# The pooling tile, Z of the sample and the last sample tiles of a hybrid S5 layer moved

**Trace summary.** The page is one execution under the profiler, slowest core; times in us unless marked ns, Lnnn a source line. Parts: engine busy times, 40 slices in busy tenths (PEclk is TensorE's granted clock), DMA queues, the critical chain, the costliest instruction groups (busy, mean ns, idle before and its releaser), DMA issues.

```text
span 1260.5 us, 20881 instructions; the slowest of 8 cores (1239.4 to 1260.5 us)
## 1 busy us (share of the span) xinstructions
PE 1030.4 (82%) x6666; PEld 525.8 (42%) x6666; DVE 763.6 (61%) x1580; ACT 505.2 (40%) x725; POOL 293.4 (23%) x308
## 2 busy tenths in 40 slices
PE   0397259096889997679998979969999799999996
PEld 0364244065434443344443445424444345444443
DVE  7897589913377889867777110557338842361167
ACT  3376478424342221278882101125215474430000
POOL 2487368701002410000006000002063200033000
PEclk9999669589899999799998978989999998999999
DMA  9895657899977688567543785499946516634524
GB/s 210 186 251 157 126 114 195 186 250 265 167 153 147 108 153 195 125 149 137 119 90 91 166 178 147 82 239 230 180 116 122 113 67 152 133 69 115 100 51 84
DMA packets 90731, 186.53 MB, mean 148 GB/s; under 512 B 48320, under 2 KB 54272, under 8 KB 82176
## 3 DMA queue, kind: packets, MB, share of 16 engines
q0 software_dynamic: 15936, 78.42, 37.0%
q1 hardware_dynamic: 58400, 92.94, 26.7%
q10 hardware_dynamic: 16288, 13.83, 3.4%
HBM read 219.29 MB, written 40.08 MB: 206 GB/s over the span
## 4 chain that ended last, share of the span: by engine, by line
PE 46%; DVE 22%; DMA 12%; issue 9%; ACT 4%; POOL 4%; DVEq 1%; SPq 1%; ACTq 0%; POOLq 0%
PE psum L859 22%; PE psum L1156 10%; PE psum L1145 5%; DVE T1S L1779 4%; DMA RS<-st 3%; DVE T1S L1776 3%; POOL W0R L749 2%; DMA vT<-v 2%; DVE RS L1783 2%; PE psum L853 2%; DVE T2S L1777 2%; DMA Cm<-cmat 2%; DMA s5wS<-u 2%; PE psum L953 2%; PE psum L944 2%
## 5 line engine op out<-in xcount | busy, mean ns | idle before, releaser
L859 PE MATMUL psum<-h2T,wring 128*128 128x512 bf16 x1024 | 224.2, 382 | 6.0 <-ACT h2T L1194 6.0
L1156 PE MATMUL psum<-wring,hid 128*128 128x512 bf16 x768 | 174.4, 390 | 7.0 <-ACT hid L1419 4.7
L859 PEld LDWEIGHTS psum<-h2T,wring 128*128 128x128 bf16 x1024 | 100.5, 98 | 128.9 <-issue 10.4
L1918 DVE TENSOR_TENSOR rl<-psum,gate 128x512 f32<-128x512 f32 x32 | 22.1, 691 | 159.7 <-PE psum L1156 147.0
L1156 PEld LDWEIGHTS psum<-wring,hid 128*128 128x128 bf16 x768 | 76.1, 100 | 102.4 <-issue 17.4
L1432 ACT ACTIVATE rl<-psum,bias 128x512 f32<-128x512 f32 x128 | 87.2, 683 | 68.7 <-PE psum L859 63.2
L714 POOL DMA_DIRECT2D wring<-w x32 | 17.1, 535 | 360.6 <-PE psum L859 235.6
L859 PE MATMUL psum<-hTP,wring 128*128 128x512 bf16 x384 | 88.3, 384 | 1.7 <-ACT ZS L1176 1.4
L1900 DVE TENSOR_TENSOR hid<-rl 128x512 bf16<-128x512 f32 x48 | 41.8, 882 | 58.9 <-ACT rl L1432 58.9
L1072 PE MATMUL psum<-vT,wring 128*128 128x512 bf16 x256 | 57.0, 386 | 12.4 <-DMA vT<-v 12.4
L1779 DVE TENSOR_TENSOR T1S<-T1S,T2S 128x128 f32<-128x128 f32 x128 | 58.2, 454 | 13.4
(11 more groups left out here) (231 smaller groups left out, 1968.1 us busy)
## 6 DMA issues: line engine op xcount, KB each, us to landing
wring<-w POOLq DMA_DIRECT2D x32, 1024.0 KB, 11.3
wring<-w_ada POOLq DMA_DIRECT2D x12, 1024.0 KB, 16.6
xsl<-xin SPq DMA_DIRECT2D x16, 512.0 KB, 10.5
xj<-xin SPq DMA_DIRECT2D x128, 64.0 KB, 2.4
x1s<-xj SPq DMA_DIRECT2D x16, 512.0 KB, 5.2
xf<-x1s SPq DMA_DIRECT2D x16, 512.0 KB, 10.6
yout<-xf SPq DMA_DIRECT2D x124, 64.0 KB, 15.7
wy<-WYb ACTq DMA_DIRECT2D x16, 256.0 KB, 3.7
```

Of the source, the lines that this page charges most:

```text
L859: t = e.matmul(b[:], lhsT=wv[:, k, cols], rhs=rhs[:, k, ts], start=(k == 0), stop=(k == nk - 1))
L1156: t = e.matmul(b[:], lhsT=hid[:, 8 * ks + k, tb * 128:(tb + 1) * 128], rhs=wv[:, k, :], start=(ks == 0 and k == 0), stop=(ks == 3 and k == 7))
```

**Starting point.**

| | before |
|---|---|
| median of 3 runs | 1262.42 us (1260.92 to 1265.06) |
| the profiled execution's own time | 1261.56 us |
| its span on the slowest core (all cores 1239.4 to 1260.5) | 1260.5 us |
| busy: PE, DVE, ACT, POOL | 1030.4, 763.6, 505.2, 293.4 us |
| 130 to 157 us: PE busy, granted clock, DMA engines' busy share | 5.09 us, 0.66, 0.67 |
| 157 to 190 us | 18.84 us, 0.61, 0.54 |
| 208 to 252 us | 15.23 us, 0.68, 0.85 |
| 252 to 297 us | 44.97 us, 0.90, 1.00 |
| 297 to 340 us | 27.44 us, 0.84, 0.97 |

**Task.**

```python
def token_mixer(h, s0_f, s0_b, grid_w, lp):
    z = h @ lp['w_in'] + lp['b_in']
    u_a, u_b, g_a, g_b = ...                         # S5, pooling and two gate parts
    y_f, sf = s5_direction(u_a, s0_f, ..., reverse=False)
    y_b, sb = s5_direction(u_a, s0_b, ..., reverse=True)
    v = jax.nn.gelu(y_f + y_b)
    v = v * jax.nn.sigmoid(v @ lp['w_glu'] + lp['b_glu'])
    ya = v @ lp['w_proj_a']
    yb = pool_mix(u_b, lp['w_pool'], lp['pool_scale'], grid_w) @ lp['w_proj_b']
    merged = jax.nn.sigmoid(g_a) * ya + jax.nn.sigmoid(g_b) * yb
    return merged @ lp['w_out'] + lp['b_out'], sf, sb

def trunk_layer(x, mod, s0_f, s0_b, grid_w, lp):
    h = layer_norm(x) * (1.0 + mod[:, 1]) + mod[:, 0]
    tm, sf, sb = token_mixer(h, s0_f, s0_b, grid_w, lp)
    x = layer_norm(ALPHA * x + mod[:, 2] * tm, ...)
    h2 = layer_norm(x) * (1.0 + mod[:, 4]) + mod[:, 3]
    f = jnp.square(jax.nn.relu(h2 @ lp['w_mlp1'] + ...)) @ lp['w_mlp2'] + ...
    return layer_norm(ALPHA * x + mod[:, 5] * f, ...), sf, sb
```

**Modification.**

- The ring's order of tiles: the pooling tile (ub) comes behind ada 4 and 5 instead of ahead of them. ada 4 and 5 are now loaded after G block 7, ub when the sample's transposes are done, ahead of the gather.
- The last two sample tiles (14, 15) get places of their own in the ring, 24 and 28 KB in, where before they used slots 0 and 1 of the sample's own tiles again. They are loaded with tiles 12 and 13.
- The scan of the prompts needs no T1P; only its fifth chunk waits for the last stores of WZ. Layer norm statistics and scales of the sample move up on VectorE, and ScalarE's norm steps, wy and kept states change places.
- The W0 product 4 stands ahead of the first transposes of the sample.
- Z of the sample has eight input places (five new ones, and three of those of Y again) instead of four. Five are loaded ahead of the first Y, and each Z stands one block behind its Y and ub.
- The store of W0R to DRAM is issued behind the v stores of block 6; the cached state behind the fifth Z. The v loads follow six weight tiles instead of two in GpSimd's queue.

```diff
-NXA = 8
+NXA = 10
-XSLOT = tuple(range(8)) + tuple(range(6)) + (0, 1)
+XSLOT = tuple(range(8)) + tuple(range(6)) + (8, 9)
+XSEM = tuple(range(8)) + tuple(range(8))
...
     t += [(("ua", w), dr.w_ua[w], 4096) for w in range(2)]
+    t += [(("ada", w), dr.w_ada[w], 4096) for w in range(4, 6)]
     t += [((0, "ub"), dr.w_ub[0], 4096)]
-    t += [(("ada", w), dr.w_ada[w], 4096) for w in range(4, 6)]
     for hf in range(2):
...
     WZ = [mp.put("WZ%d" % i, [128, 2, 8, 8, 16], BF16, at(24 + 4 * i)) for i in range(2)]
-    xsl = [mp.put("xsl%d" % i, [128, D], F32, at((32, 36, 40, 44, 112, 116, -8, -4)[i])) for i in range(NXA)]
+    xsl = [mp.put("xsl%d" % i, [128, D], F32, at((32, 36, 40, 44, 112, 116, -8, -4)[i])) for i in range(8)]
+    xsl += [mp.nc.alloc_sbuf_tensor_at("xsl%d" % i, [128, D], F32, offset=wring_at + (4 * i - 8) * KB) for i in range(8, NXA)]
     X1 = mp.put("X1", [128, 8, 8, 16], F32, at(48))
...
-    T1P = mp.put("T1P", [128, 2, 4, 64], F32, at(64))
+    s5z = [mp.put("s5z%d" % i, [128, 3, 8, 128], BF16, at(90 + 6 * i)) for i in range(5)] + s5w[0][0:3]
...
         def load_z(gb):
-            e.wait_ge(*(full_at("Y", 0, 2 * (gb + 4) + 1) if gb < 4 else full_at("Z", 1, 4 * (gb - 4) + 3)))
-            ld(s5w[0][gb % 4][:, 0:2], dr.wz[gb], s5w_in[gb % 4])
-            ld(s5w[0][gb % 4][:, 2], dr.u[1, gb], s5w_in[gb % 4])
+            if gb >= 5:
+                e.wait_ge(*full_at("Y", 0, 2 * (gb - 1) + 1))
+            ld(s5z[gb][:, 0:2], dr.wz[gb], z_inputs(gb)[0])
+            ld(s5z[gb][:, 2], dr.u[1, gb], z_inputs(gb)[0])
...
         e.wait_ge(*full_at("A", 0, 15))
-        for q in range(12, 14):
+        for q in range(12, 16):
             load_x(q)
...
         ld(bub[:], dr.bub.partition_broadcast(128), lam_bub_st_in)
-        e.wait_ge(*full_at("A", 1, 7))
-        for q in range(14, 16):
-            load_x(q)
         e.wait_ge(*free_at("A", 1, 15))
...
             load_y(0, gb)
+        e.wait_ge(*full_at("w0", 0, 15))
+        e.wait_ge(*full_at("A", 1, 15))
+        for gb in range(5):
+            load_z(gb)
         for gb in range(8):
             if gb + 4 < 8:
                 load_y(0, gb + 4)
-            if gb >= 4:
-                load_z(gb - 4)
+            if 5 <= gb + 1 < 8:
+                load_z(gb + 1)
             store_v(0, gb)
-        for gb in range(4, 8):
-            load_z(gb)
-        e.wait_ge(w0_in, 1024)
-        ld(dr.w0, W0R[:], w0_out)
-        e.wait_ge(*full_at("Y", 0, 15))
+            if gb == 6:
+                e.wait_ge(w0_in, 1024)
+                ld(dr.w0, W0R[:], w0_out)
+        e.wait_ge(*full_at("Z", 1, 19))
         ld(RS[:, 0], dr.st0, lam_bub_st_in)
...
             e.wait_ge(v_out[gb % 2], 128 * (gb // 2 + 1))
+            e.wait_ge(*full_at("Z", 1, 4 * (0, 0, 1, 1, 1, 2, 2, 2)[gb] + 3))
             e.dma_start(out=vT[0][:, gb, :], in_=dr.v[0, gb].rearrange("p j n -> p (j n)")).then_inc(v_in_q, 16)
...
             g_block(sub)
+            if sub == 7:
+                load_to(8)
             if sub == 9:
-                load_to(7)
                 e.dma_start(out=bandP[:].rearrange("p a b c -> p (a b c)"), in_=dr.c_bandp).then_inc(identb_band_in, 16)
                 e.dma_start(out=bandS[:].rearrange("p a b -> p (a b)"), in_=dr.c_bands).then_inc(identb_band_in, 16)
                 e.dma_start(out=wpool[:].rearrange("p a b -> p (a b)"), in_=dr.w_pool[0]).then_inc(identb_band_in, 16)
-            if sub == 11:
-                load_to(9)
         e.wait_ge(*free_at("A", 1, 15))
+        load_to(tile_no[0, "ub"] + 1)
         for blk in range(8):
             gather(blk)
-        load_to(tile_no[0, "glu", 1] + 1)
+        load_to(tile_no[0, "pb", 0] + 1)
         for gb in range(8):
...
             if hf == 0:
-                e.wait_ge(uz_in[gb % 3], 16 * (gb // 3 + 1))
+                e.wait_ge(z_in[gb % 3], 16 * (gb // 3 + 1))
                 e.wait_ge(*free_at("wz", 0, 2 * gb))
                 e.wait_ge(*free_at("wz", 0, 2 * gb + 1))
                 w, u = WZT[gb % 4], Uz[gb % 3]
             else:
-                e.wait_ge(s5w_in[gb % 4], 64 + 32 * (gb // 4 + 1))
-                w, u = s5w[0][gb % 4], s5w[0][gb % 4][:, 2]
+                e.wait_ge(*z_inputs(gb))
+                w, u = s5z[gb], s5z[gb][:, 2]
             for g4 in range(2):
...
         e.wait_ge(wz_made, 16)
+        w0(4)
         transposes("A", 1, 0, xs[1], (ln_done["A"], 8))
-        w0(4)
         w0(5)
...
             ub(0, hT[0], gb, gb + 1)
+            if gb:
+                z(1, gb - 1)
+        z(1, 7)
         for gb in range(8):
-            z(1, gb)
             pooling(0, gb, gb + 1)
...
         wy(7)
+        for q in range(8, 11):
+            sd("A", 1, q % 8)
         for gb in range(5, 8):
             z0(gb)
-        for q in range(8, 14):
+        for q in range(11, 14):
             sd("A", 1, q % 8)
+        wy(8)
         for q in range(8, 12):
             normed("A", 1, q % 8, xsl[XSLOT[q]])
+        wy(9)
+        kern(4)
+        for q in range(14, 16):
+            sd("A", 1, q % 8)
         for i in range(4):
             e.wait_ge(wz_out[i], 32)
         modulated("A", 1, 0, hT[1], sc1p, sh1)
-        for q in range(12, 14):
+        for q in range(12, 16):
             normed("A", 1, q % 8, xsl[XSLOT[q]])
-        wy(8)
-        wy(9)
-        kern(4)
         keep_p(0, 0)
-        for q in range(14, 16):
-            sd("A", 1, q % 8)
-        for q in range(14, 16):
-            normed("A", 1, q % 8, xsl[XSLOT[q]])
         wy(10)
-        keep_p(0, 1)
-        keep_p(1, 0)
         wy(11)
         kern(5)
         modulated("A", 1, 1, hT[1], sc1p, sh1)
+        keep_p(0, 1)
+        keep_p(1, 0)
         ua(1, 0)
+        wy(12)
+        ua(1, 1)
         keep_p(0, 2)
         keep_p(1, 1)
-        wy(12)
-        ua(1, 1)
         ua(1, 2)
...
         e.wait_ge(kept_p[1], 8)
-        y(0)
         for gb in range(8):
-            for j in range(4 * gb, 4 * gb + 4, 2):
-                z_out(1, j)
+            y(0, gb, gb + 1)
+            for j in range(4 * gb - 4, 4 * gb, 2):
+                if gb:
+                    z_out(1, j)
+        for j in (28, 30):
+            z_out(1, j)
+        for gb in range(8):
             pooling(0, gb, gb + 1)
...
             wz_products(blk)
+        ch.ready()
+        ch.last = None
+        ch.done(e.tensor_copy(out=AAp, in_=AA[:]))
+        ch.done(e.tensor_copy(out=BBp, in_=BB[:]))
+        ch.done(e.memset(RP[:, 0], 0.0))
         for q in range(8, 11):
...
         z_out(0, 23)
-        for q in range(12, 14):
-            ln_stats(q)
-        for j in (25, 27, 29, 31):
-            z_out(0, j)
-        for i in range(2, 4):
-            e.wait_ge(wz_out[i], 32)
-        ch.ready()
-        ch.last = None
-        ch.done(e.tensor_copy(out=AAp, in_=AA[:]))
-        ch.done(e.tensor_copy(out=BBp, in_=BB[:]))
-        ch.done(e.memset(RP[:, 0], 0.0))
+        for q in range(8, 11):
+            scales("A", 1, q % 8)
+        ln_stats(12)
+        z_out(0, 25)
+        z_out(0, 27)
+        ln_stats(13)
+        z_out(0, 29)
+        z_out(0, 31)
         ch.ready()
...
                         e.wait_ge(scan_p[h], 4 * c)
-                    e.tensor_tensor(out=T1P[:, :, :, gs], in0=RP[:, c % 8, :, :, gs], in1=Ab[:, :, :, gs], op=ALU.mult).then_inc(scan_p[h], 1)
+                    if h == 0 and c == 4:
+                        for i in range(2, 4):
+                            e.wait_ge(wz_out[i], 32)
+                    if c >= 7 and (c + 1) % 4 == 0:
+                        e.wait_ge(kept_p[h], (c + 1 - 8) // 4 + 1)
+                    e.tensor_tensor(out=RP[:, (c + 1) % 8, :, :, gs], in0=RP[:, c % 8, :, :, gs], in1=Ab[:, :, :, gs], op=ALU.mult).then_inc(scan_p[h], 1)
                 for h, c, gs in steps:
                     e.tensor_tensor(out=T2P[:, :, :, gs], in0=RP[:, c % 8, ::-1, :, gs], in1=Bbc[:, :, :, gs], op=ALU.mult).then_inc(scan_p[h], 1)
                 for h, c, gs in steps:
                     e.wait_ge(scan_p[h], 4 * c + 2)
-                    e.tensor_tensor(out=T2P[:, :, :, gs], in0=T1P[:, :, :, gs], in1=T2P[:, :, :, gs], op=ALU.add).then_inc(scan_p[h], 1)
+                    e.tensor_tensor(out=T2P[:, :, :, gs], in0=RP[:, (c + 1) % 8, :, :, gs], in1=T2P[:, :, :, gs], op=ALU.add).then_inc(scan_p[h], 1)
                 for h, c, gs in steps:
                     e.wait_ge(scan_p[h], 4 * c + 3)
-                    if c >= 7 and (c + 1) % 4 == 0:
-                        e.wait_ge(kept_p[h], (c + 1 - 8) // 4 + 1)
                     e.tensor_tensor(out=RP[:, (c + 1) % 8, :, :, gs], in0=T2P[:, :, :, gs], in1=zslot(c, 0)[:, :, :, gs], op=ALU.add).then_inc(scan_p[h], 1)
         scan_p_rounds(0, 1)
-        for q in range(8, 14):
-            scales("A", 1, q % 8)
-        scan_p_rounds(1, 6)
+        scales("A", 1, 3)
+        scales("A", 1, 4)
         ln_stats(14)
+        scan_p_rounds(1, 2)
+        scales("A", 1, 5)
         ln_stats(15)
```

(58 more changed lines are left out.)

**Effect.** Run time went up by 0.56%.

The changed kernel takes 1269.64 us (median of 21 runs) where the kernel before takes 1262.42 us. Some runs of both had a die at a lower clock and lie 20 to 130 us above the rest; without them the ratio is 1.0056, 95% interval [1.0037, 1.0075]: about 7 us slower. The profiled execution took 1272.26 us, with a span of 1271.2 us on its slowest core, core 3. The forecast was 20 us faster.

The account below looks back on a forecast made before the run. It took TensorE's waits of 20.3, 28.8 and 12.4 us between 130 and 340 us as what the change shortens; with the state near 314 instead of 336 and 5 us off for crowding, 1262.4 - 20 = 1242 us, range 1230 to 1256.

Parts of the forecast that it names:

- The scan starts at about 141.5 us.: VectorE's scan of the prompts: starts at about 141.5 us instead of 149.88, so ends about 8 us sooner.
- W0R near 235 us, the first Y 15 us earlier.: Ahead of the output products: W0R lands near 235 us instead of 251.4, so they start some 15 us earlier.
- Z of the sample fills between the outputs, its inputs already in place: TensorE between the output products: Z's inputs are ready, so most of its 12.4 us wait goes.
- 5 us for crowding: Deduction from the gain between 130 and 340 us: 5 us, since the DMA engines were 85 to 100% busy.
- The state load no longer waits behind the 2 MB store.: Ahead of VectorE's next stage: the W0R store moves to the seventh output block, state lands near 314 us, not 336.
- After it the order of the work is the same.: Behind the changed stretch of 130 to 340 us: work keeps its order, so the 20 us come off the end.
- I take 20 us of the end.: Whole kernel: net gain of 20 us after taking off 5 us for crowding, 1262.4 to 1242 us.
- The strongest way to the other side: Early Z inputs and pooling tile crowd the gather, W0R no earlier, v loads later: 1268 us; slower given 0.07.

**Why the prediction was wrong.**

The kernel became 7 us slower, not 20 us faster. The main cause of the measured outcome is the order in which the change issues large loads: they run ahead of, and beside, transfers that TensorE's next work waits for. With three sets of loads (three of the five early Z inputs, the first projection tiles, and ada 4 and 5) put behind those transfers, and every other part of the change kept, the kernel took 0.9834 [0.9782, 0.9885] of the time before, 21 us faster, against 1.0056 as the change stands.

There are two such places. At 240 us, 3.75 MB of Z inputs on SyncE's queue and 1.75 MB of first projection tiles on GpSimd's queue are issued ahead of the second four Y inputs and the v stores. On the slowest core the Z inputs took 34.5 us to land; the first v store of SyncE's queue was issued at 274.7 us instead of 257.1 (medians of the cores); TensorE stood 14.0 us for the first Z input and 6.1 us for a Yg buffer, and was busy 24.90 of the 45 us from 252 to 297 where before it was busy 44.97. With the projection tiles alone put back behind the v loads the time fell by 10 us, with three Z inputs alone behind the v stores by 5.6 us (at the edge of the noise), with both by 14 us. At 108 us, 2 MB of ada tiles are issued earlier than before: a 32 KB store of u took 6.0 us instead of 1.9 on the slowest core, the last input of the prompts' Z was asked for at 146.0 instead of 128.8 us, and the scan began at 153.7 instead of 149.8 us. With those tiles alone put back behind G block 11 a u store took 2.4 us on the slowest core, that input was asked for at 131.1, the scan began at 147.3, W0R landed at 235.6 instead of 245.4, and the time fell by 8 us.

Step by step:

- "The scan starts at about 141.5 us." This was the first step that failed. Taking the norm's scales and the wait for WZT's stores out of its way was right, as TensorE's wait for the normed tiles fell from 20.3 to 8.3 us. But the scan also needs every Z of the prompts, and those waited 14.2 us for Uz. The forecast took their time from the trace before and never asked what the earlier ada tiles would do to the stores of u. Even with the tiles moved back it began at 147.3, so some 6 us of the forecast came in no run.
- "W0R near 235 us, the first Y 15 us earlier." W0R landed at 245.4 instead of 250.7 (medians of the cores). GpSimd's gather was issued from 203.87 us instead of 209.15 on the slowest core, since its G blocks waited 8.34 us for the W0 product that stands behind the prompts' Z. So this step failed by the same early ada tiles: with them alone put back W0R landed at 235.6, as forecast. The first Y started at 248.8 instead of 251.2, on six of the eight cores held by the scan's last kept states; with the ada tiles alone put back at 243.3, and with all three sets at 245.3, so the 15 us came in no run.
- "Z of the sample fills between the outputs, its inputs already in place." They were not: 14.0 us of waiting in place of 12.4. An early place in a buffer does not make the data early when the DMA engines are already 85% busy; the forecast had that number and charged 5 us for crowding in all. This is the term that was mis-sized most: putting back the three sets of loads that crowd took 28 us off the changed kernel.
- "The state load no longer waits behind the 2 MB store." It landed in 6.3 us instead of 32.25, so that mechanism is right. It was issued at 329.1 instead of 303.59 us, as it stands behind the late v stores in the same queue, and landed at about 335.4 instead of 335.8: no gain on the slowest core, and 4.8 us by the medians of the cores. Nor did it set the end any longer: VectorE's first gated step came 11 us after it (341.0 after 329.9 us, medians) and waited for ScalarE's sigmoid behind the products of the gated unit, where before it came 2.8 us after it.
- "After it the order of the work is the same." From the first gated step to the end the slowest profiled core took 925.6 us after and 921.9 before, and 925.9 with the three sets of loads put back, so what is won or lost by that step is passed on to within 4 us.
- "I take 20 us of the end." The forecast's own steps do not add up to it: the state at 314 instead of 336 is 22 us, and less 5 for crowding that is 17. That the kernel with the three sets of loads put back is 21 us faster does not bear the sum out either: there the first Y started 5.9 us earlier and not 15, the state landed at 308.7 and not 314, and the first gated step, 18.6 us earlier, waited for the products of the gated unit and not for the state. The two numbers agree by luck.
- The strongest way to the other side was named, crowding of the DMA engines by the Z inputs and the pooling tile, with 1268 us; 1269.64 was measured. Giving it 7% was the error of judgement: 3.75 MB of Z inputs and 1.75 MB of projection tiles stand ahead of the v stores in the diff, and at the 250 and 265 GB/s of the two slices of the page before that cover 252 to 315 us they take some 22 us (an estimate). But its mechanism was only half the one measured: it let the v loads wait behind the six weight tiles, where the v stores ahead of them, the Z inputs and the prompts' Z were what came late, and W0R, which it had landing no earlier, landed 5.3 us earlier.

The Trainium skill, on the page "DMA: Bandwidth & Descriptors", section "Queues, rings and completion order", states that each DMA engine takes packets from its queues in turn, and works through each queue in order. The runs fit both halves: GpSimd's projection tiles, in another queue, cost 10 us, and SyncE's own Z inputs another 5 us at the first gated step (318.9 against 323.7 us) when GpSimd's were out of the way. They do not tell the order within a queue from the bandwidth that all queues share.

What stays open: the last two sample tiles, 1 MB more ahead of the u stores, were early in every run. The first load of the prompts' Z inputs was issued at 90.1 us in the changed kernel and at 92.4 with all three sets put back, instead of 85.7 before, and the last, at 131.1 us with the ada tiles put back, stayed 2.3 us later than before; no run put these two tiles back. And the three sets put back together gained 28 us against the changed kernel, where the three alone add up to 24; the intervals are too wide to say whether that is more than their sum.

**What to carry to other kernels.**

When a change frees a buffer, the load that fills it should still be issued by when its data are needed, not by when the place is free: list what is issued ahead of each small store or load that an engine waits for, in its own queue and beside it, and divide the bytes by the rate of that stretch. A stretch in which the DMA engines are 85 to 100% busy is to be treated like a busy engine, where every early megabyte moves something else back by some 4 us (an estimate, from the 250 GB/s of this stretch). And when a diff both removes waits and moves loads, the waits removed are an upper bound until every input of the next stage has been followed to its issue.

**What the runs showed of the hardware.**

- The time to issue a transfer is no constant: on SyncE's queue it rose from 0.3 to 0.8 us to as much as 7.04 and 7.93 us behind the inputs of Y (3 MB) and of Z, which were not all landed, so that a queue that only issues becomes a wait of its own (6% of the chain that ended last, 1% before).
- Stores of 32 KB felt 2 MB of weight loads in another queue threefold: 6.0 us to land instead of 1.9, and 2.4 with those loads issued later (medians of the slowest core).
- TensorE's idle time costs twice. Both kernels stand for 27 to 29 us ahead of the first Y and start it at the lower level (1.2 GHz): its first 16 matmuls take 1.86 us in each. From there the kernel before worked without a pause and had a granted clock of 0.90 from 252 to 297 us. The changed kernel waited there again, 14.0 and 6.1 us, and had 0.65: in 262 to 266 us the clock was 0.99, from 266 on, with TensorE idle, 0.50, and the 16 matmuls behind the first of these waits took 1.88 us at 279.53 us, against 1.07 us at the upper level (2.4 GHz) at 304.23 us.
